# Norms of query and key in a gated delta recurrence: from two TensorE sums per head to token columns

### Which function is being tuned?

```python
def gdn_mixer(h, w_in, w_conv, a_log, dt_bias, w_onorm, w_out):
    ...
    qkv = jax.nn.silu(causal_conv(qkv, w_conv))
    q, k, v = jnp.split(qkv, 3, axis=-1)
    ...
    q = q * lax.rsqrt(jnp.sum(q * q, axis=-1, keepdims=True) + EPS) * (1.0 / math.sqrt(d))
    k = k * lax.rsqrt(jnp.sum(k * k, axis=-1, keepdims=True) + EPS)
    beta = jax.nn.sigmoid(beta_logit.astype(jnp.float32))
    g = -jnp.exp(a_log) * jax.nn.softplus(a_logit + dt_bias)
    o = chunk_gated_delta(q, k, v, g, beta)
    o = o * lax.rsqrt(jnp.mean(o * o, axis=-1, keepdims=True) + EPS) * w_onorm.astype(jnp.float32)
    return (o * jax.nn.silu(z)) @ w_out

def chunk_gated_delta(q, k, v, g, beta):
    ...
    k_beta = k * beta[..., None]
    v_beta = v * beta[..., None]
    decay = jnp.where(causal, jnp.exp(jnp.where(causal, diff, 0.0)), 0.0)
    L = jnp.where(strict, jnp.einsum('bhnid,bhnjd->bhnij', k_beta, k) * decay, 0.0)
    T = lax.linalg.triangular_solve(eye + L, ...)
    u = T @ v_beta
    w = T @ (k_beta * jnp.exp(g_cum)[..., None])
    qk = jnp.where(causal, jnp.einsum('bhnid,bhnjd->bhnij', q, k) * decay, 0.0)
    k_dec = k * jnp.exp(g_last[..., None] - g_cum)[..., None]
    q_dec = q * jnp.exp(g_cum)[..., None]
    def step(state, xs):
        v_new = u_c - w_c @ state
        o = qd @ state + qk_c @ v_new
        state = state * jnp.exp(gl)[..., None, None] + jnp.einsum('bhck,bhcv->bhkv', kd, v_new)
        return state, o
```

### What was edited?

Before, the squares of a head's query and key were summed over partitions by TensorE with a matrix of ones, ScalarE made the inverse root, and VectorE multiplied it into query and key; the key was also multiplied by the strength beta, broadcast over the partitions by a DMA. After, query and key stay as they are. ScalarE sums the squares of the transposed key (tokens on partitions) with an accumulating activation, which gives one column per block; the columns of norm and strength go into the decay matrix, the keys and the values. The query's norm is folded into the output's norm: its squares, scaled by EPS and the head size, are added to the output's squares before the sum that TensorE makes for the output anyway.

```diff
--- before.py
+++ after.py
@@ -236,7 +236,6 @@
 
 
         FOX_HD = ML_HD = XA_HD = P
-        GDN_SCALE = P ** -0.5
         SWA_BASE = [0, P, 0, 2 * P]
         MAGIC = 1.5 * 2.0 ** 23
         TWO_PI = [2 * np.pi, 6.28125, float(np.float32(0.0019350051879882812)), 2 * np.pi - 6.28125 - 0.0019350051879882812]
@@ -244,7 +243,7 @@
 
         fox_rows = nc.dram_tensor("fox_rows", (FOX_H, T), f32, kind="Internal").ap()
         ml_rows = nc.dram_tensor("ml_rows", (2, ML_H, T), f32, kind="Internal").ap()
-        gdn_rows = nc.dram_tensor("gdn_rows", (2, GDN_H, T), f32, kind="Internal").ap()
+        gdn_rows = nc.dram_tensor("gdn_rows", (GDN_H, T), f32, kind="Internal").ap()
         rstd_mem = sb("rstd_mem", [P, MEM])
         gate_w = sb("gate_w", [P, ND, 2 * GDN_H])
 
@@ -258,11 +257,11 @@
         fox = dict(q=A(2, T), k=A(2, T), v=A(2, T), z=A(2, T), L=A(NT, T), PT=A(NT, T), cb=A(T), vt=A(NT, P),
                    c=A(T), ab=A(T), r1=A(T), ones=A(T), st=A(3, NT))
         A = carve()
-        gdn = dict(q=A(2, T), k=A(2, T), v=A(2, T), z=A(2, T), kb=A(T), qd=A(2, T), DT=A(T), LT=A(T), Tm=A(T), U=A(T),
+        gdn = dict(q=A(2, T), k=A(2, T), v=A(2, T), z=A(2, T), qd=A(2, T), DT=A(T), LT=A(T), Tm=A(T), U=A(T),
                    QK=A(T), eG=A(2, T), kd=A(T), beta=A(T), g=A(T), u=A(3 + T), t=A(T), n=A(T),
-                   S=A(P), cols=A(4, NT, 8), ea=A(1))
-
-        gdn.update(be=gdn["qd"][:, 1, :], el=gdn["qd"][:, 0, :], eg=gdn["qd"][:, 1, :], r1=gdn["DT"], r2=gdn["LT"], r3=gdn["kd"], ones=gdn["QK"],
+                   S=A(P), cols=A(4, NT, 8), ea=A(1), kss=A(NT), kr=A(NT), kroot=A(NT), kc=A(2, NT))
+
+        gdn.update(el=gdn["qd"][:, 0, :], eg=gdn["qd"][:, 1, :], r1=gdn["DT"], r2=gdn["LT"], r3=gdn["kd"], ones=gdn["QK"],
                    nwT=gdn["LT"], vn=gdn["Tm"], X=[None] + [spare[:, i, :] for i in range(6)], Uc=spare[:, 0, NT * HD:], kbg=spare[:, 6, :], vb=spare[:, 7, :])
         mem_sq = arena[:, 14 * T:14 * T + ND * MEM]
         A = carve()
@@ -358,7 +357,6 @@
         LAST_PIECE.update({LAST_FILL + at: (3 + i // BANKS, i % BANKS) for i, at in enumerate((1, 2, 4, 5, 7, 8, 9, 11, 14))})
         LAST_PIECE[LAST_FILL + 20] = (0, BANKS)
         FOURTH = tile_of("gdn_w_out", BANKS)
-        FIRST_SQUARES = {2 * ND + 2: 1, 3 * ND + 1: 2}
         WARM = 22
         JOINED = 4
         FIRST_SQ = (0, 1, 2, 0, 1, 2, 0, 2)
@@ -704,15 +702,6 @@
                 if n:
                     dve.wait_ge(s("gdn_conv"), n)
                 evac(t, F["u"][:, 3:3 + T], ahead=False)
-
-                def scaled():
-
-                    dst = F["qkv"[part - 1]][:, r % 2, :]
-                    dve.wait_ge(s("gdn_rn"), 2 * r + part)
-                    stt(dst, dst, GDN_SCALE if part == 1 else 1.0, F["n"], mult, mult).then_inc(s("gdn_qk"), 1)
-
-                if part == 2 and r == 0:
-                    scaled()
                 yield
                 if n and r == 0:
                     dve.wait_ge(s("gdn_silu"), n)
@@ -731,8 +720,6 @@
                         tap.then_inc(s("gdn_conv"), 1)
                 yield
                 yield from weight_halves(t)
-                if part == 1 or part and r:
-                    scaled()
 
             first = gdn_tile(0, 0)
             take(tile_of("gdn_w_gates", 0), ahead=False)
@@ -759,7 +746,7 @@
             for _ in range(5):
                 next(third)
             dve.wait_ge(s("gdn_eg"), NT + 1)
-            tt(F["be"][R8, :], F["eg"][R8, :], F["beta"][R8, :], mult).then_inc(s("rows_ready"), 1)
+            tt(F["el"][R8, :], F["el"][R8, :], F["beta"][R8, :], mult).then_inc(s("rows_ready"), 1)
             dve.wait_ge(s("rows_ready"), made("rows_ready"))
             for _ in third:
                 pass
@@ -772,9 +759,9 @@
 
                 return m.unsqueeze(1).to_broadcast([n, NT, m.shape[1]])
 
-            def column(i, h):
-
-                return F["cols"][:, i, :, h:h + 1].to_broadcast([P, NT, P])
+            def wide(column):
+
+                return column.unsqueeze(2).to_broadcast([P, NT, P])
 
             def gdn_columns():
 
@@ -793,19 +780,23 @@
 
             def gdn_head(h, fill, more):
 
-                q_, k_ = (F[n][:, h % 2, :] for n in "qk")
+                q_ = F["q"][:, h % 2, :]
                 gdn_decay(h)
-                dve.wait_ge(s("gdn_B"), 16 * (h + 1))
-                dve.wait_ge(s("gdn_qk"), 2 * h + 2)
-                tt(F["kb"], k_, F["kb"], mult).then_inc(s("gdn_kb"), 1)
+                if h:
+                    gdn_out_squares(h - 1)
                 fill(GDN_FILL["tok"])
                 if h == GDN_H - 1:
                     gdn_gate(h - 1)
                 dve.wait_ge(s("gdn_tok"), 2 * h + 1)
-                step(tt(chunks(F["kbg"]), chunks(ps_att[:, 1, :]), column(1, h), mult))
-                tt(chunks(F["kd"]), chunks(ps_att[:, 1, :]), column(2, h), mult).then_inc(s("gdn_kd"), 1)
+                dve.wait_ge(s("gdn_kss"), h + 1)
+                step(tt(chunks(F["kbg"]), chunks(ps_att[:, 1, :]), wide(F["cols"][:, 1, :, h]), mult))
+                dve.wait_ge(s("gdn_kroot"), h + 1)
+                step(tt(F["kc"], F["cols"][:, 0:3:2, :, h], F["kr"].unsqueeze(1).to_broadcast([P, 2, NT]), mult))
+                tt(chunks(F["kd"]), chunks(ps_att[:, 1, :]), wide(F["kc"][:, 1, :]), mult).then_inc(s("gdn_kd"), 1)
                 dve.wait_ge(s("gdn_tok"), 2 * h + 2)
-                tt(chunks(F["vb"]), chunks(ps_att[:, 2, :]), column(0, h), mult).then_inc(s("gdn_vb"), 1)
+                tt(chunks(F["vb"]), chunks(ps_att[:, 2, :]), wide(F["kroot"]), mult).then_inc(s("gdn_vb"), 1)
+                dve.wait_ge(s("gdn_decay"), h + 1)
+                step(tt(chunks(F["DT"]), chunks(F["DT"]), wide(F["kc"][:, 0, :]), mult))
                 dve.wait_ge(s("gdn_vb"), h + 1)
                 if 0 < h < GDN_H - 1:
                     gdn_gate(h - 1)
@@ -814,7 +805,6 @@
                 fill(GDN_FILL["squares"])
                 fill(GDN_FILL["A"])
                 dve.wait_ge(s("gdn_A"), 2 * h + 1)
-                dve.wait_ge(s("gdn_decay"), h + 1)
                 step(tt(F["LT"], ps_att[:, 0, :], F["DT"], mult))
                 if h == 0:
                     step(dve.memset(chunks(F["U"])[HD:, :, 0:HD], 0.0))
@@ -851,6 +841,7 @@
                         dve.wait_ge(s("gdn_T"), 5 * h + l)
                         if l == 3:
                             dve.wait_ge(s("gdn_eG"), h + 1)
+                            dve.wait_ge(s("gdn_silu"), 3 * h + 1)
                             step(tt(F["qd"][:, h % 2, :], q_, F["eG"][:, h % 2, :], mult))
                         if l == 4 and 0 < h < GDN_H - 1:
                             gdn_out_scale(h - 1)
@@ -881,6 +872,11 @@
                         dve.wait_ge(s("gdn_state"), made("gdn_state"))
                     fill(1)
 
+            def gdn_out_squares(h):
+
+                dve.wait_ge(s("gdn_osq"), h + 1)
+                tt(sq[:, 0, :], sq[:, 0, :], sq[:, 1, :], add).then_inc(s("gdn_osum"), 1)
+
             def gdn_gate(h):
 
                 dve.wait_ge(s("z_silu"), h + 17)
@@ -921,6 +917,7 @@
                     fill(1)
                 for _ in pieces:
                     pass
+            gdn_out_squares(GDN_H - 1)
             gdn_gate(GDN_H - 1)
             gdn_out_scale(GDN_H - 1)
             split(v_tmp[:], y_hi[:, GDN_H - 1, :], y_lo[:, GDN_H - 1, :], "y_ready")
@@ -1360,9 +1357,9 @@
                 ins.then_inc(s("act_step"), 1)
                 act.wait_ge(s("act_step"), made("act_step"))
 
-            def root(o, i, signal):
-
-                step(activation(o, i, ACT.Ln, bias=EPS))
+            def root(o, i, signal, eps=EPS):
+
+                step(activation(o, i, ACT.Ln, bias=eps))
                 activation(o, o, ACT.Exp, scale=-0.5).then_inc(s(signal), 1)
                 act.wait_ge(s(signal), made(signal))
 
@@ -1484,11 +1481,7 @@
 
             def gdn_rows_G(h):
 
-                act.dma_start(F["eG"][:, h % 2, :], gdn_rows[0, h].partition_broadcast(P)).then_inc(s("gdn_G"), 16)
-
-            def gdn_rows_beta(h):
-
-                act.dma_start(F["kb"], gdn_rows[1, h].partition_broadcast(P)).then_inc(s("gdn_B"), 16)
+                act.dma_start(F["eG"][:, h % 2, :], gdn_rows[h].partition_broadcast(P)).then_inc(s("gdn_G"), 16)
 
             def gdn_tile(r, part):
                 dst = F["qkvz"[part]][:, r % 2, :]
@@ -1499,17 +1492,12 @@
 
                     t, n, j = tile_of("gdn_w_in", part * 8 + r), 3 * r + part, part * 8 + r
                     act.wait_ge(bank_read(t), reads(t))
+                    act.wait_ge(s("gdn_silu"), n)
                     activation(F["t"], F["u"][:, 3:3 + T], ACT.Copy, scale=col("gdn_w_conv", 3 * 24 + j)).then_inc(s("gdn_tap"), 1)
 
                 if r and part < 2:
                     tap()
                 yield
-                if part:
-                    use(ACT.Exp)
-                    act.wait_ge(s("gdn_ss"), 2 * r + part)
-                    if 2 * r + part > 1:
```

(53 more changed lines are left out.)

### What does the profiler show before the change?

How to read it: one execution, slowest core, us unless ns; L and a number is a source line. 1 busy time by engine, 2 the same in 40 slices (tenths; PEclk the granted TensorE clock), 3 DMA queues, 4 the chain that set the end, 5 groups by cost and what they waited for, 6 DMA issues and landing times.

```text
span 2008.5 us, 31639 instructions
## 1 busy us (share of the span) xinstructions
PE 1982.9 (99%) x12854; PEld 1595.8 (79%) x12854; DVE 1451.0 (72%) x2209; ACT 603.3 (30%) x1045; POOL 348.9 (17%) x317
## 2 busy tenths in 40 slices
PE   9999999999999999999999999999999999999999
PEld 7888888887777777778888877777888888888887
DVE  6666766667876777767998887676666779859973
ACT  2000122222555545423884234574310010000000
POOL 2112111111101011011111212111122212222221
PEclk9999999999999999999999999999999999999999
DMA  5333322322212122222222433221233333333332
GB/s 183 96 93 105 90 83 91 88 91 64 94 57 64 54 68 72 65 64 84 65 74 84 123 94 88 65 63 55 73 94 95 105 94 99 101 95 94 95 100 89
DMA packets 53361, 173.38 MB, mean 86 GB/s; under 512 B 6464, under 2 KB 6720, under 8 KB 53088
## 3 DMA queue, kind: packets, MB, share of 16 engines
q1 hardware_dynamic: 48112, 161.33, 26.5%
q10 hardware_dynamic: 5104, 10.03, 1.8%
HBM read 169.17 MB, written 2.16 MB: 85 GB/s over the span
## 4 chain that ended last, share of the span: by engine, by line
PE 84%; DVE 10%; ACT 3%; issue 2%; DMA 1%; ACTq 0%; DVEq 0%; SPq 0%
PE ps_lin L1935 24%; PE ps_lin L1937 23%; PE ps_lin L1936 23%; PE ps_att L1984 6%; PE ps_aux L1984 4%; DVE arena L439 3%; ACT arena L1350 2%; DVE arena L433 2%; PE ps_att L1993 2%; DVE w_lo L433 1%; DVE arena L436 1%; ACT L1356 1%; PE ps_lin L1955 1%; DVE y_lo L433 0%; PE ps_lin L1957 0%
## 5 line engine op out<-in xcount | busy, mean ns | idle before, releaser
L1935 PE MATMUL ps_lin<-xw_hi,w_hi 128*128 128x512 f32 x1704 | 689.8, 405 | 0.8 <-DVE w_lo L433 0.5
L1937 PE MATMUL ps_lin<-xw_hi,w_lo 128*128 128x512 f32 x1704 | 665.8, 391 | 0.0
L1936 PE MATMUL ps_lin<-xw_lo,w_hi 128*128 128x512 f32 x1704 | 664.9, 390 | 0.0
L415 POOL TENSOR_SCALAR w_hi<-raw 128x1024 fp32r<-128x1024 f32 (+2 forms) x309 | 345.0, 1117 | 1641.5 <-PE ps_lin L1937 1522.2
L1350 ACT ACTIVATE arena<-arena 128x512 f32<-128x512 f32 (+7 forms) x328 | 202.1, 622 | 713.1 <-DVE arena L433 323.6
L433 DVE TENSOR_TENSOR w_lo<-raw,w_hi 128x1024 fp32r<-128x1024 f32 (+2 forms) x340 | 378.2, 1115 | 45.4 <-POOL w_hi L415 17.5
L1937 PEld LDWEIGHTS ps_lin<-xw_hi,w_lo 128*128 128x128 f32 x1704 | 320.3, 188 | 68.6
L1935 PEld LDWEIGHTS ps_lin<-xw_hi,w_hi 128*128 128x128 f32 x1704 | 320.8, 188 | 67.5 <-issue 3.5
L1936 PEld LDWEIGHTS ps_lin<-xw_lo,w_hi 128*128 128x128 f32 x1704 | 321.2, 189 | 58.5
L433 DVE TENSOR_TENSOR arena<-ps_lin,rstd 128x512 f32<-128x512 f32 (+3 forms) x220 | 147.7, 671 | 193.5 <-PE ps_lin L1937 185.2
L1935 PE MATMUL ps_lin<-y_hi,w_hi 128*128 128x512 f32 (+1 forms) x544 | 205.3, 377 | 0.0
(11 more groups left out here) (188 smaller groups left out, 1676.0 us busy)
## 6 DMA issues: line engine op xcount, KB each, us to landing
raw<-in_w_up SPq DMA_DIRECT2D x44, 512.0 KB, 3.6
raw<-in_conv_w_in SPq DMA_DIRECT2D x32, 512.0 KB, 3.6
raw<-in_fox_w_in SPq DMA_DIRECT2D x32, 512.0 KB, 3.6
raw<-in_gdn_w_in SPq DMA_DIRECT2D x32, 512.0 KB, 3.6
raw<-in_w_gate SPq DMA_DIRECT2D x24, 512.0 KB, 3.6
raw<-in_swa_w_in SPq DMA_DIRECT2D x20, 512.0 KB, 3.7
raw<-in_w_ml SPq DMA_DIRECT2D x16, 512.0 KB, 3.7
raw<-in_w_down SPq DMA_DIRECT2D x16, 512.0 KB, 3.6
```

What stands on the lines that cost most here:

```text
L415: pool.tensor_scalar(w_whole(n, kc * c)[0], w_raw(n, kc * c), 1.0, 0.0, mult, add).then_inc(s("w_rounded"), 1)
L1935: pe.matmul(o, wh, hi, start=first and k == 0, stop=False)
L1936: pe.matmul(o, wh, lo, start=False, stop=False)
L1937: ins = pe.matmul(o, wl, hi, start=False, stop=last and k == kc - 1)
```

### How fast was the old version?

| | |
|---|---|
| time, median of 3 runs | 2012.12 us (2011.96 to 2013.44) |
| profiled execution | 2010.26 us, span 2008.5 us |
| TensorE matmul busy | 1982.9 us, 99% of the span |
| VectorE busy | 1451.0 us, 72% |
| ScalarE busy | 603.3 us, 30% |
| chain that ended last | PE 84%, DVE 10%, ACT 3% |
| mean granted TensorE clock | 0.998 of full speed |

### What happened to the run time?

About level: a run takes 0.16% more time than it did.

| | before | after |
|---|---|---|
| median of 20 runs | 2010.62 us (2009.58 to 2013.44) | 2014.6 us (2011.86 to 2018.94) |
| ratio after to before | | 1.0016, 95% interval 1.0009 to 1.0023 |
| profiled execution, span | 2010.26 us, 2008.5 us | 2012.84 us, 2011.0 us |
| TensorE matmul busy | 1982.9 us | 1969.1 us |
| ScalarE busy | 603.3 us | 550.5 us |

The change made the kernel a little slower: 0.16%, or 3.2 us (0.0016 x 2010.62); the two medians lie 4.0 us apart and the means of the 20 runs 3.3. TensorE's busy time fell by 13.8 us, as it should without the 16 sums, and the span still grew. What filled the time shows in the list of what TensorE waited for, in the kernel after, over the whole span: the writer it waited for, total us, times, longest us.

What follows compares the result with a forecast made beforehand. TensorE was taken to bound the recurrence, 99% of the span busy. New waits (17 us in six heads, some 3 and 2 in heads 0 and 7, 0.7 at the end) gave 23 - 14 = +9 us: 2020.5 us, range 2011 to 2029.

Steps and rivals of the forecast that it cites:

- new waits: TensorE: 17 us in heads 1 to 6, some 3 and 2 in heads 0 and 7, 0.7 at the last output sum: 23.
- the removed sums: TensorE, query and key of eight heads: 16 sums over partitions gone, 0.87 us counted for each, 14 us less.
- The order: Heads 1 to 6: key products wait for ScalarE's key squares after both exponentials, start 2.5 us later, ahead of the gate.
- The size of that wait: TensorE before the decay-side matmuls, heads 1 to 6: gate ends at about 628.4, 2.8 us a head, 17 us in six.
- The four squares: ScalarE, after both exponentials at 622.80: four squares at 0.277 us, each with a 0.204 us read, end at 624.72.
- The addition of the query's squares: End of the recurrence: the last output sum waits for one more addition, 0.7 us.
- Heads 0 and 7: They lack the gate wait but start their inversion from the same late decay matrix: some 3 and 2 us.

### Why was the prediction right in direction and wrong in size?

The main cause: what the sums gave back on TensorE was spent again as waits of TensorE. ScalarE sums the key's squares only after both exponentials of the decay, VectorE's key products wait for that, and the gate that frees TensorE's bank stands behind them. With the key's squares moved ahead of the exponentials, and nothing else changed, the kernel took 2001.88 us, a ratio of 0.9955 to the kernel before, where the change as made has 1.0016.

The forecast was 2020.5 us, 8.4 above the 2012.1 us known then, from some 23 us of new waits less 14 us for the removed sums. Measured were 3.2 us more, by the ratio. So the waits outweighed the sums, as forecast, but by far less.

- **The order was read rightly.** The prediction said that the gate of the head before would end too late in heads 1 to 6, because the key products wait for ScalarE and the decay matrix gets one more multiplication. The trace after has this wait six times, 8.0 us in all. With the gate alone moved ahead of the key products the wait is gone and the kernel is 9.3 us faster than the change (ratio 0.997 to before).
- **The size of that wait was the step that failed.** It was put at 2.8 us a head, 17 us in six; it was 1.33 us, 8.0 us. Two things made it shorter by 1.5 us. The four squares were summed as square plus read, 4 x (0.277 + 0.204) = 1.92 us. They took 1.12 us (622.85 to 623.97), a block every 0.25 us, since the read of one sum lies over the next block's square: 0.8 us. And TensorE came to the gate about 0.6 us later than it did before, because of the addition in the next point.
- **The addition of the query's squares was missed in heads 1 to 6.** The forecast priced it only at the end, at 0.7 us (0.87 measured). It holds TensorE for 0.40 us in each of these six heads, 2.4 us in all, and 1.94 us in head 7. In head 2 it made TensorE ask for the gate's bank 0.6 us later (rows below).
- **The sums were sized rightly, within what could be measured.** Expected were 14 us. With 16 sums put back the kernel took 9.9 us (by ratios) to 11.6 us (by spans) more; in a repeating head, two sums are about 1.8 us (forecast 1.74). The first two gave nothing: ahead of head 0 TensorE's wait for a weight split grew from 0.54 to 1.90 us.
- **Heads 0 and 7.** Forecast were 3 and 2 us, for a late decay matrix at the start of the inversion. In head 0 two waits, 1.28 us for the key products and 0.97 us for the start of the inversion (0.22 before), make 2.0 us more. Between the starts of the key-by-key matmuls of heads 6 and 7 the changed kernel also lost 2.0 us, two removed sums included, but for other reasons than forecast: it waited 1.94 us for the addition, and a fall of TensorE's clock behind that wait cost 1.6 us (last section). Ahead of the first inversion matmuls of head 7 neither profile has a wait.

The addition in head 2, on TensorE: the value transposes stand ahead of it, the last projection piece behind it and ahead of the matmuls that need the gate's bank. The first two rows are of the kernel before, the last two of the one after:

```profile
621.50 0.60 PE L1993 MATMUL ps_att<-mats,arena 128*128 128x128 f32 x4
625.35 0.40 PE L1937 MATMUL ps_lin<-xw_hi,w_lo 128*128 128x512 f32 x1
...
621.64 0.60 PE L1985 MATMUL ps_att<-mats,arena 128*128 128x128 f32 x4
626.10 0.39 PE L1929 MATMUL ps_lin<-xw_hi,w_lo 128*128 128x512 f32 x1
```

From the transposes to that piece it is 3.85 us before and 4.46 after.

Where the two profiles stand, by starts of the same matmuls on TensorE:

| mark | before, us | after, us | after is behind by |
|---|---|---|---|
| key by key, head 1 | 582.55 | 584.88 | 2.33 |
| key by key, head 4 | 713.18 | 714.12 | 0.94 |
| key by key, head 6 | 799.35 | 800.35 | 1.00 |
| key by key, head 7 | 840.97 | 843.99 | 3.02 |
| last sum of output squares | 872.16 | 876.09 | 3.93 |
| end of the span | 2008.5 | 2011.0 | 2.5 |

The repeating heads come out about even: 43.54 us a head before and 43.08 after, from head 1 to head 4, but in the profile before 0.54 and 0.61 us of that stretch are stands that no semaphore ended; without them a head takes 43.16. Two sums gave about 1.8 us, and 1.33 + 0.40 = 1.73 us went to the two waits. With the key's squares first a head takes 41.71 us, with the gate first 41.38. The first head and the last one have no such balance, and the loss comes from them. The 1.4 us that come back between the last sum and the end lie in layers that the change doesn't touch. There both profiles have a fall of TensorE's clock, from about 1183 us before and 1188 after; summed over slices of 1 us, the clock that was missing is 3.4 us before and 1.7 after. That difference between two executions is enough for the 1.4 us.

What stays open: in three of the five profiles of changed kernels TensorE idled 1.6 to 2.1 us in the midst of 64 small matmuls of head 7, with no semaphore named. The traces point to a cause. The six profiles have 19 stands with no semaphore named in the recurrence, of 0.2 to 2.1 us, two of them in the kernel before (0.54 and 0.61 us). Each of the 19 ends 1.2 to 1.6 us after a transfer of the queue that the profile calls "instruction" (q8) has landed; for the 1.61 us of the changed kernel the landing is at 853.25 us and the end at 854.53. That fits TensorE waiting for its own instructions. No run was made on it, so it is not shown.

### What carries over to other kernels?

Work moved off the engine that binds still has to be ready when that engine asks for what lies behind it. Before such a move, write down for each wait of the binding engine how long its producer is done ahead of time (here the gate, with 0.5 us), and place the new work where the helper engine idles: the same instructions, moved ahead of two exponentials on ScalarE, took 9.3 us of waits off TensorE. Where a step is an accumulating instruction, take its pace from rows of several in a line, not from the sum of the two rows that one makes.

### What did the runs show of the hardware?

A stand of about 2 us of TensorE can cost more than itself. In the kernel after, TensorE waited 1.94 us ahead of the output's squares of head 7; then its granted clock fell. Slices of 1 us (length, busy, count, granted clock, DMA share, GB/s):

```profile
838.00:839.00 1.00, 0.00 (x0) 1.00 0.70 111
839.00:840.00 1.00, 0.59 (x2) 1.00 0.68 266
...
841.00:842.00 1.00, 1.00 (x4) 0.50 0.00 0
842.00:843.00 1.00, 1.00 (x4) 0.50 0.00 0
843.00:844.00 1.00, 1.00 (x5) 0.57 0.00 0
844.00:845.00 1.00, 1.00 (x11) 1.00 0.00 0
```

0.50 is 1.2 GHz, the lower of the two levels; the Trainium skill, "TensorE: Matmul & The Clock Gate", Part 1, names these two, and the trace agrees. From that sum to the next key-by-key matmuls it took 4.58 us (839.41 to 843.99). With the key's squares first, the same stand of 1.94 us was followed by no fall, and the same stretch took 3.02 us (829.51 to 832.53), so the fall cost 1.6 us. Of ten stands of 1.88 to 2.09 us in the recurrence of the five profiles, six were followed by a fall and four were not; before the change no stand there was longer than 0.7 us, and the clock stayed at 1.00. That the wider spread of the changed kernel's times (7.1 us against 3.9) comes from this fits, but is not shown, since only one execution of each kernel has a trace. The mean granted clock that is on record for every run goes with the time: of the six runs with the key's squares first, three at 1999.4 to 2000.4 us had 0.999, two at 2003.4 and 2003.9 us 0.997 and one at 2007.6 us 0.996.
